# Expert passes of a hybrid decoder trunk: activations stationary in the down projection, the next gather placed behind the scatter, final norm by token halves

**Trace summary.** How to read it: one execution, slowest core, us unless ns; L and a number is a source line. 1 busy time by engine, 2 the same in 40 slices (tenths; PEclk the granted TensorE clock), 3 DMA queues, 4 the chain that set the end, 5 groups by cost and what they waited for, 6 DMA issues and landing times.

```text
span 2052.4 us, 66808 instructions
## 1 busy us (share of the span) xinstructions
PE 1962.2 (96%) x31214; PEld 1742.7 (85%) x31214; DVE 392.6 (19%) x948; ACT 271.1 (13%) x579; POOL 88.2 (4%) x174
## 2 busy tenths in 40 slices
PE   7999999999999999999999799999999999999997
PEld 7888887888777788888788799999999898989896
DVE  3335331110000133533211300101000101010001
ACT  1223223000000122222320000000000000000001
POOL 4011101000000001011000000000000000000000
PEclk9999999999999999999999899999999999999999
DMA  7313123467442151311345389999999999999996
GB/s 239 123 44 102 43 84 103 144 207 244 144 144 82 42 160 47 101 45 43 107 139 204 137 335 407 407 407 407 407 407 407 407 407 407 407 407 407 407 407 240
DMA packets 214760, 482.92 MB, mean 235 GB/s; under 512 B 11582, under 2 KB 110092, under 8 KB 214668
## 3 DMA queue, kind: packets, MB, share of 16 engines
q1 hardware_dynamic: 214668, 481.54, 62.9%
HBM read 480.46 MB, written 1.05 MB: 235 GB/s over the span
## 4 chain that ended last, share of the span: by engine, by line
PE 83%; DMA 6%; SPq 4%; DVE 3%; ACT 1%; issue 1%; POOL 0%; DVEq 0%; POOLq 0%
PE bank L1190 29%; PE bank L623 18%; PE bank L1144 7%; DMA pool<-in_moe_w_down_dram 6%; PE bank L713 5%; PE bank L1071 4%; PE bank L1104 4%; SPq L2111 3%; PE bank L1087 3%; PE bank L636 2%; PE bank L677 2%; PE bank L1299 1%; SPq L2116 1%; PE bank L1034 1%; DVE pool L1814 0%
## 5 line engine op out<-in xcount | busy, mean ns | idle before, releaser
L1190 PE MATMUL bank<-pool 128*64 128x80 f32 x21504 | 759.5, 234 | 32.1 <-DMA pool<-in_moe_w_down_dram 23.5
L1190 PEld LDWEIGHTS bank<-pool 128*64 128x64 f32 x21504 | 752.6, 138 | 40.3 <-DMA pool<-in_moe_w_down_dram 25.8
L623 PE MATMUL bank<-hnT,pool 128*128 128x256 f32 x1856 | 431.5, 386 | 6.4 <-DVE pool L1876 6.4
L623 PEld LDWEIGHTS bank<-hnT,pool 128*128 128x128 f32 x1856 | 349.0, 192 | 61.7 <-issue 14.4
L1144 PEld LDWEIGHTS bank<-hnT,pool 128*128 128x128 f32 x640 | 121.6, 190 | 24.6 <-issue 9.1
L1144 PE MATMUL bank<-hnT,pool 128*128 128x256 f32 x640 | 141.2, 379 | 0.0
L2019 DVE TENSOR_TENSOR pool<-pool,bank 128x320 f32<-128x320 f32 x32 | 15.6, 488 | 637.4 <-ACT pool L1584 637.4
L713 PEld LDWEIGHTS bank<-pool 64*64 64x64 f32 x3008 | 94.8, 135 | 17.2 <-issue 11.3
L713 PE MATMUL bank<-pool 64*64 64x32 f32 (+2 forms) x3008 | 103.4, 221 | 2.6 <-DVE pool L1660 1.6
L1584 ACT ACTIVATE pool<-bank 128x320 f32<-128x320 f32 x32 | 14.0, 437 | 675.5 <-PE bank L1190 675.5
L561 POOL TENSOR_TENSOR pool<-pool,level_mask 128x256 f32<-128x256 f32 x72 | 51.9, 736 | 782.1 <-DVE pool L1736 502.1
(11 more groups left out here) (323 smaller groups left out, 1222.4 us busy)
## 6 DMA issues: line engine op xcount, KB each, us to landing
pool<-in_moe_w_up_dram SPq DMA_DIRECT2D x128, 896.0 KB, 16.6
pool<-in_moe_w_gate_dram SPq DMA_DIRECT2D x128, 896.0 KB, 16.6
pool<-in_w_in_dram SPq DMA_DIRECT2D x66, 1024.0 KB, 5.3
pool<-in_moe_w_down_dram SPq DMA_DIRECT2D x64, 1024.0 KB, 16.8
pool<-in_moe_w_down_dram SPq DMA_DIRECT2D x32, 1536.0 KB, 18.6
pool<-in_ffn_w_gate_dram SPq DMA_DIRECT2D x11, 1024.0 KB, 8.5
pool<-in_ffn_w_up_dram SPq DMA_DIRECT2D x11, 1024.0 KB, 5.7
pool<-in_ffn_w_down_dram SPq DMA_DIRECT2D x11, 1024.0 KB, 5.1
```

The source lines that it names most:

```text
L623: ins = mm(ps[:, s * T:(s + 1) * T], w[:, k, (j + s) * P:(j + s + 1) * P], hnT[:, k, :], start=(k == 0), stop=(k == KD - 1))
L1190: ins = mm(bank[rows, cs], w[:, rows], rhs, start=start, stop=stop, skip_group_check=True)
```

**Timings so far.**

| what | value |
|---|---|
| median of three runs | 2055.0 us |
| the profiled execution's own time | 2054.16 us |
| its span in the trace | 2052.4 us |
| granted TensorE clock, share of full | 0.984 |
| TensorE busy | 1962.2 us (96%) |
| TensorE weight load busy | 1742.7 us (85%) |
| VectorE / ScalarE / GpSimd busy | 392.6 / 271.1 / 88.2 us |
| moved from and to HBM | 482.92 MB, 235 GB/s over the span |
| moved between 1240 and 2052 us | 322.29 MB, 397 GB/s |

**Task.**

```python
D_MODEL, SEQ, DEPTH = 1024, 256, 2
D_FF_DENSE, N_EXPERTS, TOP_K, D_FF_EXPERT = 2816, 8, 2, 3584

for layer in range(DEPTH):
    hn = rmsnorm(x, norm_mix_g[layer])
    proj = hn @ w_in[layer]
    ...
    merged = (gates[:, :, 0] * (o_a @ w_branch_gdn[layer])
              + gates[:, :, 1] * (o_b @ w_branch_rwkv[layer])
              + gates[:, :, 2] * (o_c @ w_branch_sb[layer]))
    x = x + merged @ w_out[layer]
    hn = rmsnorm(x, norm_ffn_g[layer])
    x = x + (swiglu(hn, ...) if layer % 2 == 0 else moe_swiglu(hn, ...))
return rmsnorm(x, final_norm_g)

def moe_swiglu(h, router_w, w_gate, w_up, w_down):
    logits = (tokens @ router_w).astype(jnp.float32)
    top_vals, top_idx = lax.top_k(logits, TOP_K)
    top_w = jax.nn.softmax(top_vals, axis=-1)
    ...
    for e in range(N_EXPERTS):
        y = swiglu(tokens, w_gate[e], w_up[e], w_down[e])
        out = out + combine[:, e:e + 1] * y
```

**Patch.** In the expert passes, `down` now holds the activations `heT` (80 columns) stationary and streams 512 columns of the down weights; before, blocks of the weights (64 columns each, in pairs) were stationary and 80 activation columns were streamed. The result then lies in PSUM with a row for each token place, so `yT` and its transposes are gone. The gather of the next pass moves behind the scatter, with the transposes of the selection rows ahead of it and in another bank. VectorE's last pass is written out on its own after the loop, and the final norm works by token halves with ScalarE and VectorE each finishing one. The dense layer keeps its last six down tiles back (three before) and does them one token tile after the other. One opened gate in the attention stage, some interleaved projection steps and the order of the first transposes of a layer are moved.

```diff
@@ merge of scores and projection steps, attention (TensorE)
-                    some(steps, 5)
+                    some(steps, 4)
                     values(j)
@@ dense_ffn (TensorE)
-                        if f - 1 >= LAST - 2:
+                        if f - 1 >= LAST - 5:
                             kept.append(former)
@@ selection_rows (TensorE)
-                    ins = pe.transpose(B[0][0:CAP, t * P:(t + 1) * P], selw[:, t, :], ident[:])
+                    ins = pe.transpose(B[2][0:CAP, t * P:(t + 1) * P], selw[:, t, :], ident[:])
@@ experts (TensorE)
                     for half in range(2):
-                        mm(B[4 + half][:, 0:4 * CAP], zeros[:, 0:P], zeros[:, :], start=True, stop=False,
+                        mm(B[4 + half][0:CAP, :], zeros[:, 0:CAP], zeros[:, :], start=True, stop=False,
                            skip_group_check=True)
...
                                     n, at = min(f // 2, 2), f - 2 * min(f // 2, 2)
-                                    for k in range(4 * half, 4 * half + 4):
-                                        ins = columns_mm(B[4 + half], slice(k % 4 * CAP, (k % 4 + 1) * CAP),
-                                                         down_slot(n)[:, at, k * P:(k + 1) * P], heT[:, f, :],
-                                                         start=False, stop=False)
+                                    ins = mm(B[4 + half][0:CAP, :], heT[:, f, :],
+                                             down_slot(n)[:, at, half * 512:half * 512 + 512], start=False, stop=False,
+                                             skip_group_check=True)
...
-                    pe.wait_ge(sc_added, i * 4 + 4)
-                    gather(i + 1)
-
-                    for half in range(2):
-                        pe.wait_ge(yT_ready, i * 2 + (half + 1))
-                        for k in range(4):
-                            ins = pe.transpose(B[2 + half][0:CAP, k * P:(k + 1) * P], yT[:, 4 * half + k, :], ident[:])
-                        ins.then_inc(ye_mm, 1)
-                    pe.wait_ge(xg_ready, i * 2 + 4)
                     for half in range(2):
                         for t in range(NT):
...
                             ins.then_inc(sc_mm, 1)
-                    pe.wait_ge(sc_added, i * 4 + 5)
                     selection_rows(i + 1)
+                    pe.wait_ge(sc_added, i * 4 + 6)
+                    gather(i + 1)
@@ expert pass (ScalarE)
                     act.wait_ge(dwn_mm, i * (2 * NR) + (down_base + 2 * NR - 1 + half))
-                    A(yT[:, 4 * half:4 * half + 4, :], B[4 + half][:, 0:4 * CAP].rearrange("p (k n) -> p k n", k=4),
-                      ACT.Copy).then_inc(yT_ready, 1)
-                for half in range(2):
-                    act.wait_ge(ye_mm, i * 2 + (half + 1))
-                    A(ye[0:CAP, half * 512:half * 512 + 512], B[2 + half][0:CAP, :], ACT.Copy).then_inc(ye_ready, 1)
+                    A(ye[0:CAP, half * 512:half * 512 + 512], B[4 + half][0:CAP, :], ACT.Copy).then_inc(ye_ready, 1)
@@ final norm (ScalarE)
-            act.wait_ge(all_added, 1)
             for t in range(NT):
-                ins = A(hn[:, t, :], x[:, t, :], ACT.Square, accum_out=stat[:, 32 + t:33 + t])
+                act.wait_ge(all_added, t + 1)
+                ins = A(xs[:, t, :], x[:, t, :], ACT.Square, accum_out=stat[:, 32 + t:33 + t])
...
+            act.wait_ge(frms_ready, 1)
+            act.wait_ge(xf_ready, 2)
+            A(xf[:, 0, :], xf[:, 0, :], ACT.Copy, scale=stat[:, 36:37]).then_inc(fin0_ready, 1)
@@ attention and dense_ffn (VectorE)
-                opens = ((), (0, 1), (2,), (3,))
+                opens = ((0,), (1,), (2,), (3,))
...
-                    down_mm.wait(v, 0, down_mm.per_layer - 2 * (1 - t))
+                    down_mm.wait(v, 0, down_mm.per_layer - 3 * (1 - t))
@@ experts (VectorE)
-                with v.Fori(0, n_pass) as i:
+                def one_pass(i, last):
...
-                    gathered(i + 1)
                     for half in range(2):
                         for t in range(NT):
...
-                            ins.then_inc(sc_added, 1)
-                    selection_rows(i + 1)
+                            ins.then_inc(all_added if last and half else sc_added, 1)
+                    if not last:
+                        selection_rows(i + 1)
+                        gathered(i + 1)
+
+                with v.Fori(0, more) as i:
+                    one_pass(i, False)
+                one_pass(more, True)
@@ start of a layer (VectorE)
+                v.wait_ge(vec_ready, l + 1)
+                turned(l, 0, 0)
                 scaled(l, 0, 1)
-                v.wait_ge(vec_ready, l + 1)
-                for t in range(NT):
-                    turned(l, 0, t)
+                turned(l, 0, 1)
@@ final norm (VectorE) and stores (SyncE)
-            v.memset(rs[:, 60:61], 0.0).then_inc(all_added, 1)
-            v.wait_ge(frms_ready, 1)
             v.wait_ge(fgain_loaded, 16)
             for t in range(NT):
-                stt(x[:, t, :], x[:, t, :], stat[:, 36 + t:37 + t], fgain, ALU.mult, ALU.mult).then_inc(fin_ready, 1)
+                v.wait_ge(all_added, t + 1)
+                ins = tt(xf[:, t, :], x[:, t, :], fgain, ALU.mult)
+            ins.then_inc(xf_ready, 1)
+            v.wait_ge(xf_ready, 2)
+            v.wait_ge(frms_ready, 1)
+            ts(xf[:, 1, :], xf[:, 1, :], stat[:, 37:38], None, ALU.mult).then_inc(fin_ready, 1)
...
+                sp_.wait_ge(*((fin0_ready, 2), (fin_ready, 1))[t])
+                sp_.dma_start(out[0, t * P:(t + 1) * P, :], xf[:, t, :]).then_inc(out_stored, 16)
```

More of the change, by code:

```diff
@@ L112, in build @@
         eps_c = sb("eps_c", [P, 4])
-        zeros = sb("zeros", [P, 4 * CAP], mybir.dt.bfloat16)
+        zeros = sb("zeros", [P, 512], mybir.dt.bfloat16)
         stat = sb("stat", [P, 64])
@@ L220, in build @@
         top[0] = MRING * SLOT
+        xf = pool[:, 0:NT * D].rearrange("p (t n) -> p t n", t=NT)
+        xs = pool[:, NT * D:2 * NT * D].rearrange("p (t n) -> p t n", t=NT)
         xgT = region(KD * CAP).rearrange("p (k n) -> p k n", k=KD)
         heT = region(FB * CAP).rearrange("p (j n) -> p j n", j=FB)
-        yT = region(KD * CAP).rearrange("p (k n) -> p k n", k=KD)
         sge = region(FB * CAP).rearrange("p (j n) -> p j n", j=FB)
@@ L437, in build @@
         he_silu, he_ready, hid_mm, dwn_mm = ff_silu.handle, ff_ready.handle, proj_mm.handle, down_mm.handle
-        yT_ready = sem("yT_ready")
-        ye_mm = sem("ye_mm")
         ye_ready = sem("ye_ready")
@@ L448, in build @@
         marg_exp = sem("marg_exp")
+        fin0_ready, xf_ready = marg_exp, oneh_ready
         def over(ap, n):
@@ L2005, in selection_rows @@
                 v.wait_ge(selT_mm, i + 1)
-                v.tensor_copy(selwT[0:CAP, :], B[0][0:CAP, 0:T]).then_inc(selT_ready, 1)
+                v.tensor_copy(selwT[0:CAP, :], B[2][0:CAP, 0:T]).then_inc(selT_ready, 1)
             def experts():
@@ L2012, in experts @@
                 pass_table()
-                n_pass = v.value_load(pass_expert[0:1, 0:1], min_val=MIN_PASSES, max_val=MAX_PASSES)
+                more = v.value_load(pass_expert[0:1, MAX_PASSES + 1:MAX_PASSES + 2], min_val=MIN_PASSES - 1,
+                                    max_val=MAX_PASSES - 1)
                 gathered(0)
                 selection_rows(0)
-                with v.Fori(0, n_pass) as i:
+                def one_pass(i, last):
                     for r in range(NR):
@@ L2170, in _ @@
             rest_of_pass(more, e)
[L2171 to L2174, removed]
+            for t in range(NT):
+                sp_.wait_ge(*((fin0_ready, 2), (fin_ready, 1))[t])
+                sp_.dma_start(out[0, t * P:(t + 1) * P, :], xf[:, t, :]).then_inc(out_stored, 16)
             sp_.wait_ge(out_stored, 32)
```

**Estimate beforehand.** The weight stream bounds the passes before, TensorE after: 104 + 18.6 - 1.5 = 121 us a pass, +104 us over eight, less 10 us of gains (3 + 3 + 4), from 2055 to 2149 us; 8 in 10 between 2128 and 2166.

**Effect.** Change in run time: +3.6%.

| | before | after |
|---|---|---|
| median | 2056.11 us (2054.35 to 2058.61, 4 runs) | 2130.45 us (2128.87 to 2132.3, 4 runs) |
| ratio to before | | 1.0361, 95% interval 1.0343 to 1.0379 |
| span of the profiled execution | 2052.4 us | 2130.6 us |
| TensorE busy | 1962.2 us | 2086.2 us |
| weight load busy | 1742.7 us | 1615.6 us |

The span is that of the one profiled execution of each kernel; the times in the experiments are set against seven runs of the kernel before, median 2056.46 us.

A forecast was written before the change was run, and what follows sets the result against it.

The forecast's parts named there:

- The weight stream set the passes before: Eight expert passes, about 861 us: DMA share 1.03 at 407 GB/s, recurring every 108.2 us, so the weight stream sets a pass.
- The stream's wait is the slack of TensorE: Expert passes before: narrow matmuls idle 32.1 us in all, about 4 us a pass, so TensorE's own path is near 104 us.
- A wide matmul record of 512 columns costs 0.448 us: Down projection: 112 records a pass at 0.448 us make 50.2 us against 31.6 us before, 18.6 us more TensorE work.
- The boundary of a pass gets shorter by 1.5 us: Between passes: result transposes, one eviction and the last add's wait go; the gather no longer hides the first eviction; 1.5 us less.
- A pass becomes 121 us: Each expert pass: 104 + 18.6 - 1.5 = 121 us, 13 us more than before; eight give +104 us.
- 3 us from the last gather: End of the expert passes: about 3 us saved on the last gather, which nothing waits for after the change.
- The sum, 2149 us, and its range, 2128 to 2166: Whole kernel: 2055 + 104 - 10 = 2149 us, 8 in 10 between 2128 and 2166; slower 0.96.
- 4 us from the earlier transposes, opened gates and regrouped dense tiles: Outside the expert passes: 4 us saved by earlier transposes, opened gates and the regrouped dense down tiles.
- 3 us from the final norm by halves: End of the kernel: 3 us saved by doing the final norm by halves.
- The strongest way to the other side: Down projection: wide matmul under about 0.32 us keeps TensorE behind the 108.2 us stream, total about 2045 us; faster 0.03.

**Why the prediction was right, and where its terms were off.**

The main cause of the loss is the down projection's new form. Holding the 80 activation columns stationary and streaming 512 weight columns costs TensorE 12.17 us a round, where the old form (64-column blocks of weights stationary in pairs, 80 columns streamed) costs 224 x 0.03475 = 7.78 us (reckoned from 2752 narrow records in a row that took 95.63 us, in the kernel before with a lightened stream). That is 4 x 4.39 = 17.6 us a pass, in eight passes. The kernel before had only 6.0 us of room for it under the weight stream, so TensorE now sets the pass: 118.6 us where waits for the down weights had recurred every 108.2. With the down projection alone put back and all else as changed, the kernel took 2042.05 us against 2130.45; with it alone put into the kernel before, 2155.87 us against 2056.46 (seven runs of the kernel before).

Point by point:

- **The weight stream set the passes before.** Right. With one load of each later round cut by a third (4.8% of the bytes) and every engine's work unchanged, the kernel before fell to 2015.93 us, and a pass from 108.2 to 102.2 us. No load was left in the chain of waits of its second to sixth pass; one stood there again in each of the last two.
- **The stream's wait is the slack of TensorE, 4 us a pass, so its own path is 104 us.** Off by 1.8 us. The path measured 102.2 us, so the slack was 6.0. The 32.1 us of idle time named beside the matmul group, divided by eight, was not all that could be had. A pass of 108.18 us held 6.2 us of idle TensorE, and the one of 102.20 us held 1.2, so 5.0 us were waiting; and 2773 equal records were busy 101.97 us or more in a starved pass (up to 103.55 where the clock fell) and 100.97 us (of 2772 records) in the one that was not starved. The waits stand in seven of the eight passes, too.
- **A wide matmul record of 512 columns costs 0.448 us, 50.2 us a pass.** The mechanism held, the size was a little high. The records took 12.17/28 = 0.4347 us, 48.7 us a pass. The dense layer's group, from which the price was taken, divides busy time by records and so probably counts the ends of short bursts; in the passes 28 stand in a row. A kernel with 448 columns in place of 512 took 0.3814 us for a record and 2082.04 us in all, so the price is columns and not instructions.
- **The boundary of a pass gets shorter by 1.5 us.** It did. In the pass of 102.20 us the narrow records and the gather took 95.63 us; four rounds of 672 records at 0.03475 us are 93.4, which leaves 8.8 us of boundary, an estimate. After the change it was 7.3 us.
- **A pass becomes 121 us.** It became 118.59. The terms above give 102.2 + 17.6 - 1.5 = 118.3; the forecast had 104 + 18.6 - 1.5. So the own path was put 1.8 us too high and the price of the new form 1.0 us, both in one direction. The pass came out 2.4 us under the forecast, 19 us over eight passes.
- **3 us from the last gather, for which nothing waits now.** Right in size: the last pass took 115.34 us, 3.3 less than 118.59. Against that, the first pass took 121.0 us, 2.4 more.
- **The sum, 2149 us, and its range, 2128 to 2166.** From the first pass to the end of the last scatter +101 us had been forecast (+104, less 3 for the last gather) and +87.1 were measured; outside it -7 and -8.9. Of the 19 us too many in the passes, 4.9 were made good by another error: eight times 108.2 us had been taken for the passes before, and they had taken 860.7 us and not 865.6. The range had no term for an error of the slack, which alone makes 14 us over eight passes, and its upper bound (0.461 us a record, 3 us of gains outside) adds up to 2167.5. The measured 2130.45 us lies 2.5 us above the lower bound, so that it fell inside is in part luck.
- **4 us from the earlier transposes, opened gates and regrouped dense tiles.** The first pass began 8.1 us sooner (1174.10 for 1182.19), and nearly all of the gain lies in one stage, attention. Two lines of the tiles of attention, of before and then of after (duration ns min/median/max; first start to last start us), frame that stage:

```profile
L1546 ACT ACTIVATE oT<-bank x8: 383/383/384, 322.6 to 1045.4; 128x256 f32<-128x256 f32 x8
...
L1857 DVE TENSOR_TENSOR oT<-pool,bank x4: 680/683/686, 302.9 to 993.7; 128x512 f32<-128x512 f32 x4
```

```profile
L1537 ACT ACTIVATE oT<-bank x8: 383/383/384, 319.0 to 1037.8; 128x256 f32<-128x256 f32 x8
...
L1847 DVE TENSOR_TENSOR oT<-pool,bank x4: 680/683/689, 304.8 to 991.0; 128x512 f32<-128x512 f32 x4
```

  From VectorE's last multiply to ScalarE's last copy, layer 1 took 1045.4 - 993.7 = 51.7 us and then 1037.8 - 991.0 = 46.8 us, 4.9 less. In layer 0 the first of these copies came 19.7 us and then 14.2 us behind the first multiply, 5.5 less. The same stretch by windows, before and then after (stretch, length, busy us and records of TensorE, weight load, VectorE, ScalarE and GpSimd, granted clock, DMA share, GB/s):

```profile
298.00:322.00 24.00, 20.80 (x103) 16.63 (x103) 8.58 (x17) 8.07 (x15) 2.44 (x6) 0.93 0.31 104
```

```profile
298.00:322.00 24.00, 23.78 (x131) 19.54 (x130) 9.30 (x19) 10.55 (x21) 2.40 (x6) 1.00 0.40 131
```

  TensorE's projection matmuls had waited 6.4 us in two places for VectorE's copy of an opened gate (the copies begin at 312.1 us in layer 0) and wait 0.4 us now. So the gain lies where the gate copies and the projection steps were moved; neither of the two edits was tried alone. The dense layer gained nothing that lasts: its first residual add comes 8.2 us sooner (682.3 for 690.5), but the lead over the kernel before was 3.1 us ahead of the dense layer (first branch product at 352.1 for 355.2) and 2.7 us in layer 1 (842.8 for 845.5). The earlier transposes at the start show no gain either: the first output of a mixer came at 156.6 us for 154.7. It varies by as much without a change: between 154.5 and 156.9 us in three kernels with the old start, and between 153.8 and 156.6 us in three with the new one. Counted from there to the first pass, the gain is 1027.5 - 1017.5 = 10.0 us, and attention's 5.5 and 4.9 us account for it.
- **3 us from the final norm by halves.** It gave 0.8 us: 8.7 us from the last scatter to the end, 9.5 before. The chain at the end, of before and then of after, shows what took the place of the second square and the second multiply:

```profile
2043.98 2.19 ACT hn L1600 x4
...
2046.76 1.29 DVE x L2057
```

```profile
2121.99 0.57 issue
2122.56 2.36 DVE pool L2052 x2
...
2125.01 1.15 ACT pool L1593
```

  VectorE multiplies both halves by the gain before either is scaled, 2.36 us, and ScalarE's scaled copy comes behind that. The multiply and the scale, one instruction of 1.29 us before, are now two in a row.
- **The strongest way to the other side: a wide matmul under 0.32 us would leave the weight stream in the lead.** It did not come; the record was 0.4347 us.

The Trainium skill bears on two of these. "TensorE: Matmul & The Clock Gate", section "Part 3: Packing small matmuls — row/col tiling", says that a stationary operand with fewer than 128 columns leaves part of the array idle. These traces agree: with 80 of 128 columns filled the same products took 12.17 us a round, and with pairs of 64 they took 7.78 us, a ratio of 1.56 beside 128/80 = 1.6. "FP8 and Floating Point Precision", section "TensorE Precision Notes", says that a true float32 product makes four passes through the array. The trace agrees: a product stands as two records of 0.4347 us for 512 columns, which by an estimate is 2 x 0.4347 x 2400 / 512 = 4.08 cycles of the full clock (2.4 GHz) a column.

**What to carry to other kernels.**

Count the columns streamed before turning a matmul around. With 80 tokens stationary, 512 weight columns stream where 4 x 80 = 320 columns of activations did, and saved weight loads, transposes and copies don't pay for that. An engine that is second to a weight stream has only the difference as room: here 6.0 us a pass, against which 17.6 us were spent, while the moves of order in the same change were worth 14.4 us with the old form (2042.05 for 2056.46) and 25.4 us with the new one (2130.45 for 2155.87). Measure that room by lightening the stream, since the idle time named in the profile read it too small here (4 us a pass where 6.0 were measured).

**What the hardware showed that was not expected.**

TensorE can be slow for some us after a short starvation has ended. In the kernel before, at the end of one pass, it was busy 1.48 of 3.6 us while it waited for down weights; the granted clock then fell from 1.00 to 0.53, near the lower of its two levels (1.2 GHz, against 2.4), and was back at 1.00 five us later. The windows of the kernel before around that wait (stretch, length, busy us of TensorE, weight load, VectorE, ScalarE and GpSimd, granted clock, DMA share, GB/s):

```profile
1375.00:1378.60 3.60, 1.48 (x45) 1.31 (x39) 0.89 (x2) 0.67 (x2) 0.00 (x0) 1.00 1.03 412
1378.60:1381.00 2.40, 2.40 (x38) 2.40 (x40) 0.00 (x0) 0.00 (x0) 0.00 (x0) 0.53 1.02 404
1381.00:1384.00 3.00, 3.00 (x76) 3.00 (x74) 0.00 (x0) 0.00 (x0) 0.00 (x0) 0.81 1.03 406
1384.00:1387.00 3.00, 3.00 (x92) 3.00 (x90) 0.00 (x0) 0.41 (x1) 0.00 (x0) 1.00 1.03 406
...
1591.00:1595.00 4.00, 1.88 (x56) 1.71 (x52) 0.89 (x2) 0.81 (x2) 0.00 (x0) 1.00 1.03 410
1595.00:1600.00 5.00, 5.00 (x145) 5.00 (x147) 0.00 (x0) 0.00 (x0) 0.00 (x0) 1.00 1.03 407
```

The 288 records behind that wait took 11.82 us, and 10.18 us behind a like wait at 1594.96 us where the clock stayed at 1.00. Why one wait was followed by the lower clock and the other not is open. Three of the first seven passes before show a mean clock of 0.98 and the others 1.00. In a kernel bound by the stream this costs nothing: the next waits ended at 1486.79 and 1594.96 us, 108.2 us apart whatever the clock; in the attention stage, where a wait for VectorE came with a mean clock of 0.93 over 24 us, part of the 5 us that went with that wait may be clock.
